# A hybrid encoder kernel: the differential attention and the RWKV gate each joined to the output projection that follows them

### Which function is being tuned?

```python
# layer 0
a = (p[:, :, 0] - lam * p[:, :, 1])            # two softmax maps per head
o = einsum('bhqk,bhkv->bqhv', a, v)            # per block of 128 queries
o = rms_norm(o, subln_g) * (1.0 - lam_init)    # per head of 128
mixed = concatenate([u, o], axis=-1) @ w_out;  h = h + mixed
# layer 1
S = S * w_t + sa[..., None] * b_t + v_t[..., None] * k_t     # forward and backward
y_t = einsum('bhij,bhj->bhi', S, r_t)
y = layer_norm(y_f + y_b, ln_g, ln_b, GN_EPS)  # per head of 64
bonus = sum(r * k_dir * r_k) * v               # v as it was
h = h + ((y + bonus) * g) @ w_o
# both layers
h = h + cross_attention(rms_norm(h), ...);  h = h + squared_relu_mlp(rms_norm(h), ...)
```

### What does the change do?

The stages `stage_diff` and `stage_rwkv_out` become classes whose instructions `stage_layer` puts ahead of its own, in one block. While they run, the outputs 0 to 3 of the projection are summed chunk by chunk in banks 4 to 7 of PSUM, at places that the part's order names (`R`); outputs 4 to 7 follow as before. The chunks are split as they come; VectorE takes the rest of the first two weight slots, which in layer 0 GpSimd did. The buffers of transposed differences, head outputs and memory keys shrink by half or more. In the recurrence the value rows are multiplied by a centring matrix where they were transposed, and the gate stage has no mean any more.

```diff
+def products(pe, outs, chunks):                       # in stage_layer
+    for c in (int(x) for x in chunks):
+        pe.wait_ge(a_pair.s_lo, c + 1)
+        for n in (int(x) for x in outs):
+            if c == 0:
+                ws.wait(pe, n // 2)
+            m = mm3(pe, first_bank(n), ws.pair(n // 2, c, slice(n % 2 * P, (n % 2 + 1) * P)),
+                    [x[:, c, :] for x in a_pair.both], c == 0, c == 7)
+            if c == 7:
+                m.then_inc(s_of, 1)
 # TensorE of stage_layer
-            mm3_first(pe, k, num["o0"], ws, a_pair.both, lambda c: pe.wait_ge(a_pair.s_lo, c + 1))
-            for n in range(2, C):
+            part.pe(pe, lay)
+            for n in range(4, C):
 # VectorE of stage_layer
-            for c in range(C):
-                a_pair.rest(dve, c, src[:, c, :], c + 1)
-                if c in (0, 4):
-                    ws.rest(dve, c // 4)
+            part.dve(dve, lay)
+            for a in range(2):
+                for c in (2 * a, 2 * a + 1):
+                    dve.wait_ge(s_of, c + 1)
+                    dve.tensor_tensor(k.h[:, c, :], first_bank(c), k.h[:, c, :], ALU.add).then_inc(s_od, 1)
+                ws.rest(dve, 2 + a)
+                for c in (2 * a, 2 * a + 1):
+                    hx.rest(dve, c)
 # order of differential attention, 16 steps (head, block of queries), then its end
+            if 1 <= i <= 4:
+                order.append(("A", i - 1, 0))          # split a chunk of the convolution
+            for lag, kind in ((3, "o"), (4, "n"), (5, "m"), (6, "M")):
+        order += [("d", 15, 0), ("R", "01", "01"), ("m", 2, 0), ("t", 14, 0), ("R", "01", "23"), ("M", 2, 0),
+                  ("t", 15, 0), ("R", "23", "0"), ("o", 3, 0), ("R", "23", "1"), ("n", 3, 0), ("R", "01", "456"),
+                  ("R", "23", "23"), ("m", 3, 0), ("M", 3, 0), ("R", "01", "7"), ("R", "23", "4567")]
 # order of the gate: v variance, g gate product, w scaling, m split, R products
+        self.order = """v0 v1 g0 g1 w0 w1 m0 m1 v2 v3 R01-0 R01-1 g2 g3 w2 w3 m2 m3 v4 v5 R01-2 R23-0 R01-3 R23-1 g4 g5 w4 w5
+            m4 m5 v6 v7 R01-4 R23-2 R01-5 R23-3 g6 g7 w6 w7 m6 m7 R01-6 R01-7 R23-4567""".split()
-                        m = pe.matmul(k.bank(n), k.headones, y[:, c, :], start=True, stop=True)
-                        dve.scalar_tensor_tensor(y[:, c, :], k.bank(n), -1.0 / CH, y[:, c, :], ALU.mult, ALU.add)
-                        k.dve.link(dve, dve.tensor_tensor(y[:, c, :], y[:, c, :], rs[:, c % 4, 1, :], ALU.mult))
-                        k.dve.link(dve, dve.tensor_scalar(y[:, c, :], y[:, c, :], k.p("rwkv_ln_g", c),
-                                                          k.p("rwkv_ln_b", c), ALU.mult, ALU.add))
-                        dve.tensor_tensor(y[:, c, :], y[:, c, :], bon[:, c, :], ALU.add).then_inc(s_dn, 1)
+                k.dve.link(dve, dve.scalar_tensor_tensor(y[:, c, :], y[:, c, :], k.p("rwkv_ln_g", c), self.rs[:, c % 4, :],
+                                                         ALU.mult, ALU.mult))
+                dve.scalar_tensor_tensor(y[:, c, :], y[:, c, :], k.p("rwkv_ln_b", c), self.bon[:, c, :],
+                                         ALU.add, ALU.add).then_inc(self.s_dn, 1)
+                if c == 1:
+                    lay.ws.rest(dve, 0)
+                elif c == 3:
+                    lay.ws.rest(dve, 1)
 # recurrence
+                k.dve(dve.scalar_tensor_tensor(centre[:, :], k.headones, -1.0 / CH, k.ident, ALU.mult, ALU.add))
-                            m = pe.transpose(bank(kind, p, 0)[:, i * P:(i + 1) * P], pin[:, b, 3, i * P:(i + 1) * P], k.ident)
+                            m = pe.matmul(bank(kind, p, 0)[:, i * P:(i + 1) * P], pin[:, b, 3, i * P:(i + 1) * P],
+                                          centre[:, :], start=True, stop=True)
```

More of the change, by code:

```diff
@@ L871, in _, with __init__ @@
                 pool.wait_ge(s_vvout, 32)
[L874 to L892, removed]
-        order = []
[L897 to L900, removed]
+class Differential:
+    def __init__(self, k, cat):
+        KB = 1024
+        self.k, self.cat = k, cat
+        self.sc = k.place(86 * KB, "scores", [P, 4, T])
+        self.dif = k.place(94 * KB, "difference", [P, 2, T])
+        self.dt = k.place(98 * KB, "difference_t", [P, 4, T])
+        self.o = k.place(106 * KB, "head_out", [P, T])
+        self.osq = k.place(108 * KB, "head_sq", [P, T])
+        self.rs = k.place(110 * KB, "diff_rs", [P, T])
+        self.kt = k.place(112 * KB, "mem_keys1", [P, 2, MEM])
+        self.st = k.place(114 * KB, "softmax_stats", [P, 32, 3])
+        self.s_e, self.s_dif, self.s_oc, self.s_rs, self.s_om = (
+            k.sem("diff_" + n) for n in ("exp", "dif", "out", "rs", "scaled"))
+        self.s_kf, self.s_ke, self.s_ko = (k.sem("mem_keys1_" + n) for n in ("summed", "taken", "out"))
+        order = []
+        for i in range(16):
+            order += [("s", i, 0), ("s", i, 1), ("k", i // 2, i % 2)]
+            if 1 <= i <= 4:
+                order.append(("A", i - 1, 0))
+            if i:
@@ new lines, in __init__ @@
+            if i >= 2:
+                order.append(("t", i - 2, 0))
+        order += [("d", 15, 0), ("R", "01", "01"), ("m", 2, 0), ("t", 14, 0), ("R", "01", "23"), ("M", 2, 0),
+                  ("t", 15, 0), ("R", "23", "0"), ("o", 3, 0), ("R", "23", "1"), ("n", 3, 0), ("R", "01", "456"),
+                  ("R", "23", "23"), ("m", 3, 0), ("M", 3, 0), ("R", "01", "7"), ("R", "23", "4567")]
+        self.order = order
+        jobs = [x for x in order if x[0] in "ston"]
+        j0 = k.take_jobs(len(jobs))
@@ new lines, in __init__, with sp, pe @@
+        self.num = {x: j0 + n for n, x in enumerate(jobs)}
+        self.s0 = k.slot_plan([(self.s_kf, 2 * a + 2) for a in range(4)], split=False)
+    def sp(self, sp, lay):
+        self.k.load_weights(sp, self.k.at + NW)
+    def pe(self, pe, lay):
+        k, num, dif, dt = self.k, self.num, self.dif, self.dt
+        HP = (slice(0, CH), slice(CH, P))
+        for x in self.order:
+            kind, i, c = x
+            n = num.get(x)
+            if kind == "s":
+                h, q = divmod(i, 4)
+                k.take(pe, n)
+                pe.matmul(k.bank(n), k.q[HP[c], h, q * P:(q + 1) * P], k.keys[HP[c], h, :],
+                          start=True, stop=True).then_inc(k.done(n), 1)
+            elif kind == "k":
+                if c == 0:
+                    if i % 2 == 0:
+                        k.w_wait(pe, self.s0 + i // 2)
+                    if i:
+                        pe.wait_ge(self.s_ke, i)
+                for b in range(4 * c, 4 * c + 4):
+                    m = pe.matmul(k.ps[:, 4, 0:MEM], k.w[:, (self.s0 + i // 2) % NW, b, (i % 2) * P:(i % 2 + 1) * P],
+                                  k.memt[:, b, :], start=(b == 0), stop=(b == 7))
+                if c:
+                    m.then_inc(self.s_kf, 1)
+            elif kind == "t":
+                k.take(pe, n)
+                pe.wait_ge(self.s_dif, i + 1)
+                for kc in range(4):
+                    m = pe.transpose(k.bank(n)[:, kc * P:(kc + 1) * P], dif[:, i % 2, kc * P:(kc + 1) * P], k.ident)
+                m.then_inc(k.done(n), 1)
+            elif kind == "o":
+                h = i
+                k.take(pe, n)
+                for q in range(4):
+                    k.wait_freed(pe, num[("t", 4 * h + q, 0)])
+                for kc in range(4):
+                    m = pe.matmul(k.bank(n), k.v0[:, kc, h * P:(h + 1) * P], dt[:, kc, :],
+                                  start=(kc == 0), stop=(kc == 3))
+                m.then_inc(k.done(n), 1)
+            elif kind == "n":
+                k.take(pe, n)
+                k.wait_freed(pe, num[("o", i, 0)])
+                pe.matmul(k.bank(n), k.ones, self.osq[:, :], start=True, stop=True).then_inc(k.done(n), 1)
+            elif kind == "R":
+                if (i, c) == ("01", "01"):
+                    pe.wait_ge(self.s_ke, C)
+                lay.products(pe, i, c)
@@ new lines, in dve @@
+    def dve(self, dve, lay):
+        k, num, sc, dif, st, o = self.k, self.num, self.sc, self.dif, self.st, self.o
+        dve.wait_ge(k.s_bias, 16)
+        for x in self.order:
+            kind, i, c = x
+            n = num.get(x)
+            if kind == "s":
+                h, q = divmod(i, 4)
+                u = 2 * i + c
+                k.wait_full(dve, n)
+                if u >= 4:
+                    dve.wait_ge(self.s_dif, (u - 4) // 2 + 1)
+                x0 = q * P
+                dve.tensor_tensor_reduce(sc[:, u % 4, :], k.bank(n), k.bias[:, h, x0:x0 + T][:, ::-1], -1.0, 1e30,
+                                         ALU.add, ALU.min, st[:, u, 0:1]).then_inc(k.free(n), 1)
+            elif kind == "A":
+                lay.pair.rest(dve, i, self.cat[:, i, :], i + 1)
+            elif kind == "d":
+                u = 2 * i
+                dve.wait_ge(self.s_e, u + 2)
```

(229 more changed lines are left out.)

302 lines of the change are left out of this document (33 added, 269 removed).

### What does the profiler show before the change?

How to read it: one execution, slowest core, us unless ns; L and a number is a source line. 1 busy time by engine, 2 the same in 40 slices (tenths; PEclk the granted TensorE clock), 3 DMA queues, 4 the chain that set the end, 5 groups by cost and what they waited for, 6 DMA issues and landing times. The chain is left out here.

```text
span 2049.3 us, 38369 instructions
## 1 busy us (share of the span) xinstructions
PE 1915.7 (93%) x16905; PEld 1545.7 (75%) x16905; DVE 1040.2 (51%) x1395; ACT 741.4 (36%) x991; POOL 177.7 (9%) x133
## 2 busy tenths in 40 slices
PE   6899898999999999899979999999689999999997
PEld 4788556878888888657758888889458778888886
DVE  4794463435432442465529887777274444423422
ACT  4331474325321332133733343342254334313322
POOL 1000001001000001220002311111011010000000
PEclk8999999999999999999989999999899999999998
DMA  5223323212333232344231111110432122332321
GB/s 180 83 83 124 139 82 124 82 42 87 99 105 101 83 112 93 103 146 142 84 128 42 47 47 47 48 47 24 182 134 94 51 83 83 103 103 82 103 83 41
DMA packets 162735, 187.82 MB, mean 92 GB/s; under 512 B 9546, under 2 KB 150007, under 8 KB 161035
## 3 DMA queue, kind: packets, MB, share of 16 engines
q1 hardware_dynamic: 159008, 172.48, 25.8%
q0 software_dynamic: 2912, 12.71, 1.5%
q10 hardware_dynamic: 650, 0.19, 0.0%
HBM read 160.18 MB, written 20.99 MB: 88 GB/s over the span
## 5 line engine op out<-in xcount | busy, mean ns | idle before, releaser
L332 DVE TENSOR_TENSOR weights_lo<-w,weights_hi 128x2048 fp32r<-128x2048 f32 x106 | 242.8, 2291 | 231.9 <-ACT weights_hi L319 231.9
L319 ACT ACTIVATE weights_hi<-w 128x2048 fp32r<-128x2048 f32 x110 | 210.1, 1910 | 248.8 <-PE ps L347 239.0
L345 PE MATMUL ps<-x_hn_hi,weights_hi 128*128 128x512 f32 x640 | 252.7, 395 | 0.0
L347 PE MATMUL ps<-x_hn_hi,weights_lo 128*128 128x512 f32 x640 | 249.2, 389 | 0.0
L346 PE MATMUL ps<-x_hn_lo,weights_hi 128*128 128x512 f32 x640 | 249.0, 389 | 0.0
L345 PE MATMUL ps<-f_hidden_hi,weights_hi 128*128 128x512 f32 x512 | 199.2, 389 | 0.0
L346 PE MATMUL ps<-f_hidden_lo,weights_hi 128*128 128x512 f32 x512 | 199.2, 389 | 0.0
L347 PE MATMUL ps<-f_hidden_hi,weights_lo 128*128 128x512 f32 x512 | 199.2, 389 | 0.0
L1415 DVE SCALAR_TENSOR_TENSOR f_relu<-ps,x_squares 128x512 f32<-128x512 f32 x64 | 44.1, 691 | 191.1 <-PE ps L347 172.5
L346 PEld LDWEIGHTS ps<-x_hn_lo,weights_hi 128*128 128x128 f32 x640 | 120.2, 188 | 26.2 <-issue 1.4
L345 PEld LDWEIGHTS ps<-x_hn_hi,weights_hi 128*128 128x128 f32 x640 | 120.2, 188 | 26.2 <-issue 1.4
(11 more groups left out here) (331 smaller groups left out, 3501.5 us busy)
## 6 DMA issues: line engine op xcount, KB each, us to landing
w<-in_ffn_w_up_dram SPq DMA_DIRECT2D x32, 1024.0 KB, 5.4
w<-in_ffn_w_down_dram SPq DMA_DIRECT2D x32, 1024.0 KB, 5.1
w<-in_xattn_w_kv_dram SPq DMA_DIRECT2D x16, 1024.0 KB, 5.4
w<-in_ab_w_in_dram SPq DMA_DIRECT2D x10, 1024.0 KB, 5.7
w<-in_xattn_w_q_dram SPq DMA_DIRECT2D x8, 1024.0 KB, 5.1
w<-in_xattn_w_o_dram SPq DMA_DIRECT2D x8, 1024.0 KB, 5.1
w<-in_ab_w_out_dram SPq DMA_DIRECT2D x4, 1024.0 KB, 5.0
w<-in_rwkv_w_r_dram SPq DMA_DIRECT2D x4, 1024.0 KB, 6.7
```

Of the source, the lines that this page charges most:

```text
L319: act.activation(hi, raw, ACT.Copy).then_inc(k.w_hi_ready, 1)
L332: eng.tensor_tensor(lo, raw, hi.bitcast(F32), ALU.subtract).then_inc(k.w_lo_ready, 1)
L345: pe.matmul(out, lhs[0], rhs[0], start=start, stop=False)
L347: return pe.matmul(out, lhs[1], rhs[0], start=False, stop=stop)
```

### How fast was the old version?

| what | value |
|---|---|
| median of 3 runs | 2049.52 us (2049.41 to 2050.14) |
| the profiled execution's own time, its span | 2051.12 us, 2049.3 us |
| TensorE busy | 1915.7 us (93%) |
| VectorE busy | 1040.2 us (51%) |
| ScalarE busy | 741.4 us (36%) |
| splitting a weight slot: VectorE `rest`, ScalarE `round` | 2291 ns, 1910 ns |
| 250 to 320 us (most of differential attention): TensorE, VectorE, ScalarE busy | 58.42, 39.96, 47.56 us |
| 280 to 290 us alone: TensorE, ScalarE busy | 10.00, 9.67 us |
| 300 to 320 us: TensorE busy | 5.14 and 3.49 us of 10 each |
| 1462 to 1512 us (gate stage): TensorE, VectorE, ScalarE busy | 32.51, 29.98, 27.75 us |
| transposes of the value rows in the recurrence (line 2021) | 32, 273 ns each |

### Faster or slower?

The edit hardly moved the run time (-0.47%).

The changed kernel takes 2041.16 us (median of 4 runs, 2037.06 to 2043.12) where the kernel before takes 2049.83 us (4 runs): a ratio of 0.9953, with a 95% interval from 0.9938 to 0.9969. The forecast was 2013 us, in a range of 2002 to 2025 us. The direction was right; the gain is 8.7 us where 36 were forecast.

The account below looks back on a forecast made before the run. TensorE was taken to bound the kernel almost everywhere except the two seams. Savings of 17 us (layer 0) and 22 us (layer 1), less 2.5 us for centring, some 36 us, gave 2013 us, range 2002 to 2025.

Parts of the forecast that it names:

- The forecast's 29 us: Both seams: behind the last chunk's split stand 30 chunk products and 96 of outputs 4 to 7, taking 29 us.
- The end of attention keeps its chain: Layer 0 seam: last chunk split at about the same moment, 320.5; projection ends near 349.5, not 366, saving about 17 us.
- Last split at 1505: Layer 1 gate: last chunk split at 1505, then 29 us of products to near 1534, not 1557; about 22 us saved.
- the forecast's list of ScalarE's work: Layer 1 gate, ping-pong with VectorE: square, logarithm, exponential and two weight roundings of 1.9 us.
- The cost of centring: Centring product reads fp32 in two passes, the transpose one: 32 times about 0.1 us, 2 to 3 us lost.
- The rival on the other side: Attention: ScalarE, with chunk splits and single buffers, paces all 16 steps; 2.8 us each, 45 us, time 2058; slower 0.02.

### Why the forecast had the direction right and the size wrong

A seam here is, in layer 0, the stretch from the first product of the attention scores to the first product of cross-attention's Q, and in layer 1 the stretch from the last copy of the recurrence's y to the same product. All stretches are from one trace each.

**The main cause.** The gain is real and comes from projection products that run while attention and the gate still work: with all of them moved behind, and everything else of the change kept, the kernel takes 2051.4 us, a ratio of 0.9998 (0.9988 to 1.0008) to the kernel before, where the change has 0.9953. It is small because both parts ended late, slowed by what was put between their instructions: the last chunk was split 7.7 us later than forecast in layer 0 (328.2 us, not 320.5) and 11.9 us later in layer 1 (1516.9, not 1505). There was also less idle time to fill than the forecast booked. In layer 0 the seam shrank by 5.8 us where 17 were forecast; in layer 1 by 6.6 where 22 were (the forecast's own start and end of that projection give 23). The forecast's 29 us for the products behind the last split were nearly right: 30.6 and 31.6 us.

**"The end of attention keeps its chain" failed, and is the largest wrong term of layer 0.** The last value product came 10.6 us later (317.6 in place of 307.0). Most of it is one placement: VectorE had to take the rest of a convolution chunk ahead of the difference of the step, and for that waited 1.5 to 1.8 us for ScalarE's rounding, which stood behind the newest exponentials. The four steps with such a split took 20.9 us in place of 13.3, and all that followed came later. With only these two exchanged, the four steps took 14.2 us, the last value product came 8.0 us earlier, the seam took 122.3 us in place of 129.2, and the kernel 2034.7 us. The remaining delay lies at the end: the last difference stands behind a weight rest of 2.3 us, the last transposes behind 12 and 24 projection products, and the value product behind 30; no run moved these alone. It is partly paid back by the clock: the last value product took 3.60 us in place of 5.34, at a granted clock of 1.00, where it had been 0.60 on average from 304 to 312 us.

**The saving was counted by when products start, not by TensorE's idle time.** The forecast took the distance between two product starts off the time. In layer 0 TensorE had been idle for only 12.1 us of the 135.0 (length less busy time), so 17 us could come only with clock regained on top. With the better placement 12.7 us were saved and 2.8 us stay idle, so that bound is nearly reached. In layer 1 the forecast, 97.8 - 22 = 75.8 us for the seam, left TensorE almost no idle time: it was busy for 75.0 us in the changed kernel, and it stood idle for 8.2 us ahead of its first product, until the first y had arrived and been squared.

**"Last split at 1505" failed in layer 1.** This was the time at which the last chunk of the gate would be split. It came at 1516.9, although the recurrence had ended 2.1 us earlier than before, and this is the largest wrong term of layer 1. The four operations of VectorE for each chunk were sized well (0.69 to 0.75 us). Missing were the waits in the loop: VectorE waited 3.8 us for the roots in each later pair, of which two table loads of 1.28 us are the larger part, since logarithm and exponential each bring one (the forecast's list of ScalarE's work names no table load); and 4.0 us in all for gate products that TensorE executed behind projection products. With the gate products ahead, the seam took 85.9 us in place of 91.2, and the kernel 2035.4 us. The Trainium skill, page "ScalarE: Activation LUTs", section "Table sets: the hidden batching unit", says that ln and then exp need one load, as one set has both; the trace differs, with a load of 1.28 us ahead of each, four and four in the gate, before and after. That a shorter loop is not enough was seen when the roots were put ahead of the roundings: the last split came 5.7 us earlier after the first square, and the seam stayed at 91.1 us, since that order also left 24 more products for the end.

**A cost not seen at all: the short gate product.** The second gate product now reads 32 rows in place of 128 zero-padded ones. Alternating with products of 128 rows it made the distance between two starts 1.05 us in place of 0.86, 3 us over the 16 products. With the 128 rows put back alone, the distance was 0.86 us again, but the seam only 0.6 us shorter, which is within its scatter (91.2 to 92.5 us for the same code): the time went to waits.

**The cost of centring was put too low on TensorE; what it costs the kernel stays open.** The forecast had two passes in place of one, 32 times about 0.1 us, and 2 to 3 us lost. The two passes are seen (64 records where there were 32), and they take 4.4 us more of TensorE's time. The recurrence took 409.9 us in place of 407.0; with the transposes back it took 407.6, but kernels with the same recurrence read from 407.9 to 411.4. The removal of the mean was not tried apart: with the joined block and the shorter gate product, but no products inside, the layer 1 seam was 4.0 us shorter than before (97.8 to 93.8). The whole stretch between the seams was 4.9 us longer than before (1098.5 in place of 1093.6 us), but four other kernels with the same code there read 1092.9 to 1099.3 us, so it is no shown cost of the change.

**The rival on the other side was the right worry with the wrong mechanism.** It held that ScalarE's load and the single buffers would slow all 16 steps by 2.8 us each. Four steps were slowed, by 1.9 us each, and by the place of one instruction: with the same buffers and the same load, the exchange of two VectorE operations took most of the delay away (14.2 us for the four steps, 13.3 before the change).

### What carries over to other kernels?

Work moved into another stage's gaps can win at most TensorE's idle time there plus the clock it regains: take stretch length less busy time first, and book no more than that. Then look at each inserted instruction for what now stands behind it in its engine's order: an operation that waits for a late producer should come after those whose inputs are there already, and on TensorE the product that another engine waits for should come ahead of the filling ones. Two such exchanges of order, each alone, made the seams 6.9 and 5.3 us shorter, about as much as the whole change had won in each (5.8 and 6.6); the two together were not run.

### What did the runs show of the hardware that was not expected?

- Products of 32 and of 128 rows in turn follow each other after 1.05 us where products of 128 rows alone do after 0.86 us (fp32, 512 columns, at a granted clock of 1.00). The Trainium skill, page "TensorE: Matmul & The Clock Gate", section "Why this matters for your kernels", has one product of 32 rows take the same time as one of 128. The trace agrees in so far as both kinds take 1.05 us in the alternation; but that is 0.19 us more than where all have 128 rows.
- Less work did not mean less time at this seam: with TensorE busy for 72.0 us in place of 75.0 the seam took 90.6 in place of 91.2 us, a difference within its scatter.
- An fp32 product of 128 x 128 leaves two records and takes 0.25 us at full clock, where a transpose of the same size leaves one and takes 0.12 us (groups of four: 0.99 and 0.49 us).
- The granted clock paid part of the gain in layer 0 (0.93 before, 0.97 after, over the seam) and took some back in layer 1 (0.93 and 0.89; 0.87 to 0.91 in three traces with the same code), where TensorE now stops four times for 1.5 to 2.8 us, for squares and for splits.
